# Moving six modulation groups inside one attention loop, with a reordered weight ring, another bias load and a longer tail of the first four projections

## The chip, the cores and the metric

The kernel runs on one core of a Trainium2 chip. A core has five engines that run side by side: TensorE (PE; its weight loads are shown apart as PEld), VectorE (DVE), ScalarE (ACT), GpSimd (POOL) and SyncE (SP), which here only issues transfers. The metric is device time in microseconds, a median over executions. The kernel before takes 1672.56 us (three executions, 1672.51 to 1673.75).

## The reference

One inference step of a two-layer trunk over 384 tokens (128 context tokens and 256 latent ones, model width 1024). Each layer is a gated feed-forward half step, a token mixer and a second feed-forward half step; each of these six sublayers is normed before and after and shifted, scaled and gated by "modulation" values.

```python
def adaln(cond, w, b):
    return (jax.nn.silu(cond) @ w + b)[:, None, :]
def pre_norm(x, mod, j, g):
    return rmsnorm(x, g) * (1 + mod_chunk(mod, 3 * j + 1)) + mod_chunk(mod, 3 * j)
def post_residual(x, out, mod, j, g, w):
    return x + w * mod_chunk(mod, 3 * j + 2) * rmsnorm(out, g)
def swiglu(h, w_in, w_out):
    gate, up = jnp.split(h @ w_in, 2, axis=-1)
    return (jax.nn.silu(gate) * up) @ w_out
...
    # even layer: 4 scan heads and 8 attention heads, from one projection of 4096 columns
    s_loc = jnp.where(col_ok[:, None, :], s_loc + bias[None], -jnp.inf)
    p = jax.nn.softmax(jnp.concatenate([s_loc, s_ctx], axis=-1), axis=-1)
...
    # odd layer: short gated convolution
    return (b_gate * y) @ w_out
```

The modulation weights are 2 x 1024 x 9216 floats, as large as the mixers' weights together; the kernel multiplies them on PE too, wherever there is room.

## The kernel before, in words

Activations lie transposed: 128 features by 384 tokens in a tile, eight such tiles for the model width. Every product is made of three: a float32 operand is split into a rounded high part and the rest (HH and HL of the activations, WH and WL of the weights), and PE adds high by high, low by high and high by low (`pe_half`, L405 to L407: 24 matmuls for one output tile of 128 rows). ACT writes WH (L358), DVE subtracts and writes WL (L372).

**The ring.** All weights come through RAW, a ring of six slots of 1 MB (128 x 8 x 256 floats). `ring_order` lists the tiles in the order in which SP issues them (L479); the load of a tile waits until the tile six places ahead of it in that list is free. A tile of a projection is free when DVE has written the WL of both its halves; a modulation tile (in_mod_w, multiplied straight out of RAW by `mod_pair`, L1454, two tiles and 64 matmul records at a time) when PE is through with it. SP issues strictly in list order, so a load that waits holds all behind it.

**Modulation groups.** A group is four tiles, two calls of `mod_pair`. PE writes its product into a bank (`MOD_BANK`), ACT copies the rows out (`mod_rows_out`, L601), PE turns them (`mod_turn`, L1486), ACT copies the columns out (`mod_cols_out`, L606), DVE adds the bias and forms coefficients (`coefficients`, L983 and the next). Stage "modC" has six groups (g0 to g0+5) and belongs to sublayer 1, the even mixer.

**The even mixer** (function `even` of each engine). Its input projection has 16 tiles in1[0] to in1[15], two halves (tau) each. After the first four halves (`first_four`) come tau 4 to 11, then a loop of 27 steps over 24 attention units u (8 heads, 3 query blocks). In step s PE computes the scores of unit s (L1694 to L1696), transposes the probabilities of unit s-2 (L1704), multiplies unit s-3 by the values (L1716, L1724), and then in even steps computes half tau = 12 + s/2 of the projection, in odd steps 3 to 21 a `mod_pair`. ACT and DVE do their part of the softmax and, in odd steps, the split of a half that PE will use four halves later: in step 3 and every fourth step after it (7, 11, 15, 19) DVE finishes a projection tile, which frees its slot.

**The bias.** For each head POOL loads a strip of the bias table (219 floats in each of 128 partitions, two transfers, L539) into SUMS, and adds the window mask while it spreads the strip into 6 x 64 values of BIAS (L552). SUMS also holds KP until PE has transposed it (`kout_turned`), so the first load waits for that.

**The first four halves** (`pe_four`, called by `first_four` in every sublayer, and also for outputs). DVE and ACT make the eight activation tiles one by one, and PE takes each as it is ready (h_ready, L1020), 12 matmuls for four banks (L426 to L428). The last `tail` tiles are done bank by bank (L435 to L437), so that the first bank, and with it its slot of WH and WL, is free earlier. All tiles of the tail are waited for before its first matmul. Here tail is 1.

Of the kernel before, what the change touches and what calls it, by code (L numbers as in the profile page):

```python
# [78 lines left out]
MOD_BANK = [7, 6, 7, 3, 2, 6, 5, 2, 3, 2, 3, 2, 6, 6, 7, 6, 0, 6]  # L79
# [27 lines left out]
def ring_order():  # L107
# [7 lines left out]
    for s in range(1, 6):  # L115
        kind, middle = SUBLAYERS[s][0], {3: ("modG", 4), 4: ("modI", 4)}
        order += run(f"in{s}", 0, 2) + run(BETWEEN[s - 1], 0, 4)
        if kind == "even":
            order += run(f"in{s}", 2, 6) + run("modC", 0, 2) + run(f"in{s}", 6, 7) + run("modC", 2, 4)
            order += run(f"in{s}", 7, 9) + run("modC", 4, 8) + run(f"in{s}", 9, 10)  # L120
            for q in range(4):
                order += run("modC", 8 + 4 * q, 12 + 4 * q) + run(f"in{s}", 10 + q, 11 + q)
            order += run(f"in{s}", 14, 16)
        else:
            order += run(f"in{s}", 2, IN_SLOTS[kind])
# [23 lines left out]
def trunk(nc, x_prompt, x_sample, c, state_hgrn, cache_k, cache_v, c_ctx, mod_w, mod_b, norm_pre, norm_post,  # L149
# [5 lines left out]
    with ctx:  # L155
# [68 lines left out]
        STRIP_W = 5 * RPB_W + GRID_W  # L224
        STRIP = [SUMS[:, i * STRIP_W:(i + 1) * STRIP_W] for i in range(2)]
# [281 lines left out]
        def _(pool):  # L507
# [28 lines left out]
            def bias_load(h):  # L536
                for j in range(2):
                    off = h * RPB_H * RPB_W + (5 - j) * RPB_W + NA_COLS - 1 - (GRID_W - 1)
                    pool.dma_start(STRIP[h % 2][64 * j:64 * j + 64], bass.AP(  # L539
                        tensor=b_rpb.tensor, offset=b_rpb.offset + off,  # L540
                        ap=[[1, GRID_W], [1, STRIP_W]])).then_inc(bias_landed[h % 2], 16)

            pool.wait_ge(kout_turned, 1)
            bias_load(0)
            bias_load(1)
            for h in range(HEADS_B):
                pool.wait_ge(bias_landed[h % 2], 32 * (h // 2 + 1))
                if h >= 2:
                    pool.wait_ge(s_biased, 2 * (h - 1))
                a = STRIP[h % 2]  # L550
                rows = bass.AP(tensor=a.tensor, offset=a.offset, ap=[a.ap[0], [RPB_W, 6], [1, GRID_W]])
                pool.tensor_tensor(BIAS[h % 2], rows, WINDOW[:].rearrange("p (a b) -> p a b", a=1)  # L552
                                   .broadcast_to([P, 6, GRID_W]), ALU.add).then_inc(bias_ready, 1)
                if h < HEADS_B - 2:
                    pool.wait_ge(bias_ready, h + 1)
                    bias_load(h + 2)
# [8 lines left out]
        def _(act):  # L565
# [169 lines left out]
            def even(s):  # L735
# [46 lines left out]
                g0 = first_group("modC")  # L782
                for tau in range(12):
# [7 lines left out]
                    if tau == 9:  # L791
# [5 lines left out]
                        mod_rows_out(g0)  # L797
                mod_cols_out(g0)
                act.wait_ge(proj_out, 12)
                act.dma_start(cache_v_new[0, 0].rearrange("h t d -> t h d"),  # L800
                              BV[:, 0, :].rearrange("p (h d) -> p h d", h=HEADS_B)).then_inc(v_stored, 16)
                for step in range(24 + 3):
# [21 lines left out]
                    if step % 4 == 2 and step >= 10:  # L824
                        mod_cols_out(g0 + 1 + (step - 10) // 4)
                    if step % 4 == 3 and step >= 7:
                        mod_rows_out(g0 + 1 + (step - 7) // 4)
# [1065 lines left out]
```

## Time and profile before

| | us |
|---|---|
| median of three executions | 1672.56 |
| the profiled execution, its own time | 1673.75 |
| its span in the trace | 1671.3 |
| PE busy | 1619.9 (97%) |
| DVE busy | 834.8 (50%) |
| ACT busy | 695.4 (42%) |
| POOL busy | 41.9 (3%) |

The difference between the profiled execution's time and its span lies outside of the trace. PE's busy time counts overlapping pieces of pipelined matmuls once; a matmul of 384 columns is shown as 0.34 us but the next starts 0.17 us after it. Idle time of DVE, ACT and POOL costs nothing while PE is busy; the even mixer's loop lies between 397 and 516 us of the span, the six `first_four` at about 32, 337, 643, 930, 1222 and 1376 us.

### The profile page before, as it was taken

What the parts mean: (1) busy time and instruction counts of PE and PEld (TensorE: products, weight loads), DVE (VectorE), ACT (ScalarE), POOL (GpSimd) and SP (SyncE); (2) the same over time, 40 slices, a digit from 0 to 9 for tenths busy, and PEclk for the clock granted to TensorE, in tenths of its full rate; (3) what the DMA queues carried; (4) which work ended last, traced back from release to release, by engine and by line L of the source; (5) the groups of instructions that cost most, each with busy time, mean ns of one, the idle gap of its engine ahead of it and who ended that gap; (6) DMA issues with size and microseconds to landing.
All of it is one profiled execution on the core that took longest, in us unless ns stands there. A gap on an engine that the chain in (4) does not pass through costs nothing.

```text
span 1671.3 us, 27671 instructions
## 1 busy us (share of the span) xinstructions
PE 1619.9 (97%) x11325; PEld 1577.4 (94%) x11325; DVE 834.8 (50%) x1323; ACT 695.4 (42%) x1205; POOL 41.9 (3%) x46
## 2 busy tenths in 40 slices
PE   5999999999998999999999999999999999999997
PEld 4999999999887988999999999999999999999997
DVE  5544434463456988443434744433462866343333
ACT  3433333353453456333333633334363356333332
POOL 2000000001100000000000000000000000000000
PEclk8999999999998999999999999999999999999998
DMA  9733366667983126433333633346453465333310
GB/s 326 232 126 125 126 214 221 209 202 220 282 277 101 51 89 192 140 128 127 116 128 126 202 126 125 125 135 193 136 193 126 146 203 181 126 125 119 114 45 38
DMA packets 255663, 259.83 MB, mean 155 GB/s; under 512 B 6625, under 2 KB 253826, under 8 KB 255570
## 3 DMA queue, kind: packets, MB, share of 16 engines
q1 hardware_dynamic: 249664, 251.67, 46.6%
q10 hardware_dynamic: 4978, 4.41, 0.8%
q0 software_dynamic: 928, 2.44, 0.6%
q8 instruction: 67, 1.10, 0.3%
q14 instruction: 26, 0.21, 0.0%
HBM read 255.88 MB, written 2.62 MB: 155 GB/s over the span
## 4 chain that ended last, share of the span: by engine, by line
PE 88%; DVE 7%; issue 2%; ACT 2%; POOL 1%; DMA 1%; ACTq 0%; DVEq 0%; POOLq 0%
PE bank L405 25%; PE bank L406 25%; PE bank L407 25%; PE bank L1454 3%; PE bank L1498 1%; PE bank L426 1%; PE bank L427 1%; PE bank L428 1%; DVE X L1054 1%; DVE WL L372 1%; PE bank L1724 1%; PE bank L1505 1%; DVE HL L1020 1%; ACT WH L358 1%; DVE SUMS L1310 1%
## 5 line engine op out<-in xcount | busy, mean ns | idle before, releaser
L372 DVE TENSOR_TENSOR WL<-RAW,WH 128x1024 fp32r<-128x1024 f32 (+1 forms) x335 | 401.2, 1199 | 693.4 <-ACT WH L358 692.9
L358 ACT ACTIVATE WH<-RAW 128x1024 fp32r<-128x1024 f32 (+1 forms) x344 | 358.2, 1045 | 651.3 <-PE bank L407 638.6
L405 PE MATMUL bank<-HH,WH 128*128 128x384 f32 x1664 | 562.3, 338 | 7.3 <-DVE WL L372 3.1
L406 PE MATMUL bank<-HL,WH 128*128 128x384 f32 x1664 | 559.9, 336 | 0.0
L407 PE MATMUL bank<-HH,WL 128*128 128x384 f32 x1664 | 559.8, 336 | 0.0
L405 PEld LDWEIGHTS bank<-HH,WH 128*128 128x128 f32 x1664 | 313.4, 188 | 10.3 <-DVE WL L372 3.7
L407 PEld LDWEIGHTS bank<-HH,WL 128*128 128x128 f32 x1664 | 313.4, 188 | 0.0
L406 PEld LDWEIGHTS bank<-HL,WH 128*128 128x128 f32 x1664 | 313.3, 188 | 0.0
L405 PE MATMUL bank<-AH,WH 128*128 128x384 f32 x704 | 237.3, 337 | 0.0
L406 PE MATMUL bank<-AL,WH 128*128 128x384 f32 x704 | 236.6, 336 | 0.0
L407 PE MATMUL bank<-AH,WL 128*128 128x384 f32 x704 | 236.6, 336 | 0.0
L405 PEld LDWEIGHTS bank<-AH,WH 128*128 128x128 f32 x704 | 132.4, 188 | 0.8 <-issue 0.8
L406 PEld LDWEIGHTS bank<-AL,WH 128*128 128x128 f32 x704 | 132.4, 188 | 0.0
L407 PEld LDWEIGHTS bank<-AH,WL 128*128 128x128 f32 x704 | 132.4, 188 | 0.0
L714 ACT ACTIVATE AH<-TT 128x384 f32 (+1 forms) x88 | 45.7, 520 | 64.8 <-DVE TT L1119 64.8
L426 PE MATMUL bank<-HH,WH 128*128 128x384 f32 x192 | 66.8, 348 | 4.4 <-DVE HL L1020 2.8
L1454 PE MATMUL bank<-RAW,COND 128*32 128x128 f32 x2048 | 65.7, 282 | 0.0
L428 PE MATMUL bank<-HH,WL 128*128 128x384 f32 x192 | 64.6, 337 | 0.0
L427 PE MATMUL bank<-HL,WH 128*128 128x384 f32 x192 | 64.6, 336 | 0.0
L639 ACT ACTIVATE HH<-TT,MOD,CA 128x128 fp32r<-128x128 f32 x96 | 47.5, 544 | 37.8 <-DVE TT L1006 36.3
L1454 PEld LDWEIGHTS bank<-RAW,COND 128*32 128x32 f32 x2048 | 55.8, 113 | 7.7 <-issue 6.7
L1124 DVE TENSOR_TENSOR AL<-TT,AH 128x384 f32 (+1 forms) x88 | 48.9, 555 | 13.7 <-ACT AH L714 12.7
(225 smaller groups left out, 1419.3 us busy)
## 6 DMA issues: line engine op xcount, KB each, us to landing
RAW<-in_ffn_w_in SPq DMA_DIRECT2D x88, 1024.0 KB, 5.1
RAW<-in_mod_w SPq DMA_DIRECT2D x72, 1024.0 KB, 6.7
RAW<-in_ffn_w_out SPq DMA_DIRECT2D x32, 1024.0 KB, 5.2
RAW<-in_ab_w_in SPq DMA_DIRECT2D x16, 1024.0 KB, 8.5
RAW<-in_ffn_w_out SPq DMA_DIRECT2D x16, 768.0 KB, 4.7
RAW<-in_cv_w_in SPq DMA_DIRECT2D x12, 1024.0 KB, 6.6
RAW<-in_ab_w_out SPq DMA_DIRECT2D x4, 1024.0 KB, 8.8
RAW<-in_cv_w_out SPq DMA_DIRECT2D x4, 1024.0 KB, 5.4
```

The costliest lines, as they stand in the source:

```text
L358: e.activation(WH[:, (2 * m + b) % 4, 0:nk, :], RAW[:, p, 0:nk, b * P:(b + 1) * P], ACT.Copy).then_inc(half_hi, 1)
L372: e.tensor_tensor(WL[:, k, 0:nk, :], RAW[:, p, 0:nk, b * P:(b + 1) * P], WH[:, k, 0:nk, :].bitcast(F32), ALU.subtract).then_inc(half_ready, 1)
L405: e.matmul(out, WH[:, k, kk, :], xh(kk), start=(first and kk == 0), stop=False)
L406: e.matmul(out, WH[:, k, kk, :], xl(kk), start=False, stop=False)
L407: mm = e.matmul(out, WL[:, k, kk, :], xh(kk), start=False, stop=(last and kk == nk - 1))
L426: e.matmul(outs[b], WH[:, kh[b], kk, :], HH[:, kk, :], start=False, stop=False)
L427: e.matmul(outs[b], WH[:, kh[b], kk, :], HL[:, kk, :], start=False, stop=False)
L428: e.matmul(outs[b], WL[:, kh[b], kk, :], HH[:, kk, :], start=False, stop=False)
L639: a = act.activation(HH[:, d, t0:t1], TT[:, d % 2, t0:t1], ACT.Identity, bias=MOD[:, 24 * s + d, g:g + 1], scale=CA[:, s, d, g:g + 1])
L714: act.activation(AH[:, bass.ds(i * 6 + (j + b), 1), :], TT[:, 2 + b:3 + b, :], ACT.Copy).then_inc(act_hi, 1)
L1124: dve.tensor_tensor(AL[:, at, :], TT[:, 2 + b:3 + b, :], AH[:, at, :].bitcast(F32), ALU.subtract).then_inc(act_ready, 1)
L1454: mm = pe.matmul(bank[MOD_BANK[g]][32 * strip:32 * strip + 32, at:at + P], COND[:, kk, :], RAW[:, (p0, p1)[strip // 2], kk, half], start=( ...
```

## The change

- `ring_order`: the tiles in1[2] to in1[8] now come without modulation tiles between them, then four modC tiles and one projection tile in turn.
- PE: the two `mod_pair` calls of g0 leave tau 6 and 8 and the `mod_turn` of g0 leaves tau 10. In the loop every odd step from 1 to 23 now has a `mod_pair`, so pair n comes in step 2n+1, where it came in step 2n-1 before (n from 2). Turns come in steps 6, 10, ... 26 (before 8, 12, ... 24). Banks alternate between 2 and 3.
- ACT and DVE: rows, columns and coefficients move to other steps; the coefficients of g0+4 leave the loop and come, with those of g0+5, after it.
- POOL: the bias is loaded straight into BIAS (6 rows of 64 floats per partition), from the start and not after `kout_turned`; the mask is added in place; the load for head h+1 is issued when the scores of head h-1 have their bias.
- `first_four`: tail is 2 instead of 1, in all six sublayers.

```diff
-MOD_BANK = [7, 6, 7, 3, 2, 6, 5, 2, 3, 2, 3, 2, 6, 6, 7, 6, 0, 6]
+MOD_BANK = [7, 6, 7, 3, 2, 6, 2, 3, 2, 3, 2, 3, 6, 6, 7, 6, 0, 6]
@@ ring_order
-            order += run(f"in{s}", 2, 6) + run("modC", 0, 2) + run(f"in{s}", 6, 7) + run("modC", 2, 4)
-            order += run(f"in{s}", 7, 9) + run("modC", 4, 8) + run(f"in{s}", 9, 10)
-            for q in range(4):
-                order += run("modC", 8 + 4 * q, 12 + 4 * q) + run(f"in{s}", 10 + q, 11 + q)
+            order += run(f"in{s}", 2, 9)
+            for q in range(6):
+                order += run("modC", 4 * q, 4 * q + 4) + (run(f"in{s}", 9 + q, 10 + q) if q < 5 else [])
             order += run(f"in{s}", 14, 16)
@@ gpsimd
-                    pool.dma_start(STRIP[h % 2][64 * j:64 * j + 64], bass.AP(
+                    pool.dma_start(BIAS[h % 2][64 * j:64 * j + 64], bass.AP(
                         tensor=b_rpb.tensor, offset=b_rpb.offset + off,
-                        ap=[[1, GRID_W], [1, STRIP_W]])).then_inc(bias_landed[h % 2], 16)
-
-            pool.wait_ge(kout_turned, 1)
+                        ap=[[1, GRID_W], [RPB_W, 6], [1, GRID_W]])).then_inc(bias_landed[h % 2], 16)
+
...
-                if h >= 2:
-                    pool.wait_ge(s_biased, 2 * (h - 1))
-                a = STRIP[h % 2]
-                rows = bass.AP(tensor=a.tensor, offset=a.offset, ap=[a.ap[0], [RPB_W, 6], [1, GRID_W]])
-                pool.tensor_tensor(BIAS[h % 2], rows, WINDOW[:].rearrange("p (a b) -> p a b", a=1)
+                pool.tensor_tensor(BIAS[h % 2], BIAS[h % 2], WINDOW[:].rearrange("p (a b) -> p a b", a=1)
                                    .broadcast_to([P, 6, GRID_W]), ALU.add).then_inc(bias_ready, 1)
-                if h < HEADS_B - 2:
-                    pool.wait_ge(bias_ready, h + 1)
-                    bias_load(h + 2)
+                if 1 <= h < HEADS_B - 1:
+                    pool.wait_ge(s_biased, 2 * h)
+                    bias_load(h + 1)
@@ scalar
-                        mod_rows_out(g0)
-                mod_cols_out(g0)
...
-                    if step % 4 == 2 and step >= 10:
-                        mod_cols_out(g0 + 1 + (step - 10) // 4)
-                    if step % 4 == 3 and step >= 7:
-                        mod_rows_out(g0 + 1 + (step - 7) // 4)
+                    if step % 4 == 0 and step >= 8:
+                        mod_cols_out(g0 + step // 4 - 2)
+                    if step % 4 == 1 and step >= 5:
+                        mod_rows_out(g0 + step // 4 - 1)
...
+                        mod_cols_out(g0 + 5)
@@ vector
-                    if step == 4:
-                        coefficients(g0)
-                    if step % 4 == 3 and step >= 11:
-                        coefficients(g0 + 1 + (step - 11) // 4)
+                    if step % 4 == 1 and step >= 9:
+                        coefficients(g0 + step // 4 - 2)
...
+                coefficients(g0 + 4)
                 coefficients(g0 + 5)
@@ tensor, first_four
-                                lambda kk: pe.wait_ge(h_ready, 8 * s + kk + 1), 1)
+                                lambda kk: pe.wait_ge(h_ready, 8 * s + kk + 1), 2)
@@ tensor, even
-                    if tau in (6, 8):
-                        mod_pair("modC", tau - 6)
-                    if tau == 10:
-                        mod_turn(g0)
...
-                        if u == 1:
-                            pe.wait_ge(mod_cols, g0 + 1)
...
-                    elif 3 <= step < 22:
-                        if step == 3:
+                    elif step < 24:
+                        if step == 1:
                             pe.wait_ge(proj_out, 12)
-                        mod_pair("modC", 4 + 2 * ((step - 3) // 2))
-                    if step % 4 == 0 and step >= 8:
-                        mod_turn(g0 + 1 + (step - 8) // 4)
+                        mod_pair("modC", 2 * (step // 2))
+                    if step % 4 == 2 and step >= 6:
+                        mod_turn(g0 + step // 4 - 1)
...
-                pe.wait_ge(mod_cols, g0 + 6)
+                pe.wait_ge(mod_cols, g0 + 5)
```

SP's queue in the even mixer, from the tiles behind the first four on; in_ab_w_in are the projection's tiles, in_mod_w the modulation tiles (the first row of each fence begins with in1[2]). Before:

```order
L479 DMA RAW<-in_ab_w_in 128x8x256 x4
L479 DMA RAW<-in_mod_w 128x8x256 x2
L479 DMA RAW<-in_ab_w_in 128x8x256
L479 DMA RAW<-in_mod_w 128x8x256 x2
L479 DMA RAW<-in_ab_w_in 128x8x256 x2
L479 DMA RAW<-in_mod_w 128x8x256 x4
L479 DMA RAW<-in_ab_w_in 128x8x256
```

After:

```order
L476 DMA RAW<-in_ab_w_in 128x8x256 x7
L476 DMA RAW<-in_mod_w 128x8x256 x4
L476 DMA RAW<-in_ab_w_in 128x8x256
```

Before, four modulation tiles stood ahead of in1[8]; now none does. The load that waits for in1[8]'s slot, the sixth tile behind it, was modC[8], whose pair came in step 7; now it is modC[4], whose pair comes in step 5. The same holds for in1[9] to in1[12]: modC[12], [16], [20] and then in1[14] before, modC[8], [12], [16] and [20] now.

PE at the start of the loop, in steps 1 and 2 (bank5 and bank4 take the scores of units 1 and 2, IDENT with TT is the transposition of unit 0). Before:

```order
L1694 MATMUL bank5<-BKH,BQH 128x384
L1695 MATMUL bank5<-BKL,BQH 128x384
L1696 MATMUL bank5<-BKH,BQL 128x384
L1694 MATMUL bank4<-BKH,BQH 128x384
L1695 MATMUL bank4<-BKL,BQH 128x384
L1696 MATMUL bank4<-BKH,BQL 128x384
L1704 MATMUL bank6<-IDENT,TT 128x128
```

After:

```order
L1678 MATMUL bank5<-BKH,BQH 128x384
L1679 MATMUL bank5<-BKL,BQH 128x384
L1680 MATMUL bank5<-BKH,BQL 128x384
L1444 MATMUL bank2<-RAW,COND 32x128 x32
L1678 MATMUL bank4<-BKH,BQH 128x384
L1679 MATMUL bank4<-BKL,BQH 128x384
L1680 MATMUL bank4<-BKH,BQL 128x384
L1688 MATMUL bank6<-IDENT,TT 128x128
```

A pair of modulation tiles stands between the scores of units 1 and 2; another one has come into step 23 in the same way.

PE at the end of `first_four` of the even mixer (banks 0 to 3 take the four halves). Before:

```order
L426 MATMUL bank3<-HH,WH 128x384
L427 MATMUL bank3<-HL,WH 128x384
L428 MATMUL bank3<-HH,WL 128x384
L435 MATMUL bank0<-HH,WH 128x384
L436 MATMUL bank0<-HL,WH 128x384
L437 MATMUL bank0<-HH,WL 128x384
L435 MATMUL bank1<-HH,WH 128x384
```

After:

```order
L425 MATMUL bank3<-HH,WL 128x384
L432 MATMUL bank0<-HH,WH 128x384
L433 MATMUL bank0<-HL,WH 128x384
L434 MATMUL bank0<-HH,WL 128x384
L432 MATMUL bank0<-HH,WH 128x384
L433 MATMUL bank0<-HL,WH 128x384
L434 MATMUL bank0<-HH,WL 128x384
L432 MATMUL bank1<-HH,WH 128x384
```

Activation tiles 6 and 7 are now both taken bank by bank, 24 matmuls behind one wait, where it was tile 7 alone.

## Rows read from the trace of the kernel before

**Rows 1.** The page: busy time, and the chain that ended last.
```profile
PE 1619.9 (97%) x11325; PEld 1577.4 (94%) x11325; DVE 834.8 (50%) x1323; ACT 695.4 (42%) x1205; POOL 41.9 (3%) x46
...
PE 88%; DVE 7%; issue 2%; ACT 2%; POOL 1%; DMA 1%; ACTq 0%; DVEq 0%; POOLq 0%
```

**Rows 2.** Windows; columns as in the first row.
```profile
core 0: us, PE busy (x) PEld busy (x) DVE busy (x) ACT busy (x) POOL busy (x), PEclk, DMA share, GB/s
...
416.00:440.00 24.00, 24.00 (x238) 19.99 (x236) 8.32 (x24) 11.11 (x24) 3.96 (x6) 1.00 0.90 287
...
404.70:408.20 3.50, 3.50 (x13) 3.50 (x13) 2.49 (x6) 1.64 (x4) 0.88 (x1) 0.51 1.07 358
```

**Rows 3.** Timeline of PE, tau 6 to 10; columns: start us, us, what.
```profile
371.06 1.96 PE L1454 MATMUL bank<-RAW,COND 128*32 128x128 f32 x64
...
393.69 0.51 PE L1486 MATMUL bank<-IDENT,ROWS 128*128 128x8 f32 x4
394.05 0.36 PE L1648 MATMUL bank<-WH,HH 128*128 128x256 f32 x1
```

**Rows 4.** Timeline of PE: the 24 matmuls of step 2 lie between these two.
```profile
404.37 0.33 PE L1704 MATMUL bank<-IDENT,TT 128*128 128x128 f32 x1 [1.16 <-DVE TT L1214]
...
410.38 0.32 PE L1694 MATMUL bank<-KPH,BQH 64*128 64x128 f32 x1
```

**Rows 5.** Timeline of SP: the bursts that begin when DVE frees a slot.
```profile
414.51 9.24 SPq L479 DMA_DIRECT2D RAW<-in_mod_w  x4
423.80 0.58 SPq L479 DMA_DIRECT2D RAW<-in_ab_w_in  x1
...
434.19 8.67 SPq L479 DMA_DIRECT2D RAW<-in_mod_w  x4
...
453.67 7.98 SPq L479 DMA_DIRECT2D RAW<-in_mod_w  x4
...
472.34 9.32 SPq L479 DMA_DIRECT2D RAW<-in_mod_w  x4
```

**Rows 6.** DMA issues: second transfer of the bursts at 414.51 and 434.19; KB, us to landing.
```profile
RAW<-in_mod_w SPq DMA_DIRECT2D x1, 1024.0 KB, 7.6
...
RAW<-in_mod_w SPq DMA_DIRECT2D x1, 1024.0 KB, 10.5
```

**Rows 7.** Timeline of PE: the pairs of steps 5, 9, 13 and 17.
```profile
421.37 1.95 PE L1454 MATMUL bank<-RAW,COND 128*32 128x128 f32 x64
...
440.48 1.74 PE L1454 MATMUL bank<-RAW,COND 128*32 128x128 f32 x56
...
459.26 1.95 PE L1454 MATMUL bank<-RAW,COND 128*32 128x128 f32 x64
...
479.27 1.95 PE L1454 MATMUL bank<-RAW,COND 128*32 128x128 f32 x64
```

**Rows 8.** Timeline of PE and DVE, steps 23 to 25.
```profile
508.64 0.52 PE L1704 MATMUL bank<-IDENT,TT 128*128 128x128 f32 x3 [0.52 <-ACT SQ L811]
...
512.41 0.55 PE L1704 MATMUL bank<-IDENT,TT 128*128 128x128 f32 x3 [2.35 <-DVE TT L1214]
...
511.45 0.17 DVE L983 TENSOR_TENSOR MOD<-MOD,PAR 128x16 f32<-128x16 f32 x1
```

**Rows 9.** Timeline of PE and DVE, end of `first_four` of sublayer 2, and first half after it in sublayer 1.
```profile
658.45 0.37 PE L426 MATMUL bank<-HH,WH 128*128 128x384 f32 x1
...
660.58 0.34 PE L435 MATMUL bank<-HH,WH 128*128 128x384 f32 x1
...
663.88 0.44 PE L405 MATMUL bank<-HH,WH 128*128 128x384 f32 x1 [0.71 <-DVE WL L372]
...
659.79 0.56 DVE L1020 TENSOR_TENSOR HL<-TT,HH 128x384 fp32r<-128x384 f32 x1 [1.47 <-ACT TT L645]
...
357.95 0.41 PE L405 MATMUL bank<-HH,WH 128*128 128x384 f32 x1 [1.22 <-DVE BQL L1154]
```

**Rows 10.** DMA queues between 386 and 394 us: kind, packets, MB, share of 16 engines.
```profile
q10 hardware_dynamic: 1040, 0.26, 14.9%
```

More of the change, by code:

```diff
@@ L223, in trunk @@
         KP = SUMS[:, 0:512].rearrange("p (a b) -> p a b", a=4)
-        STRIP_W = 5 * RPB_W + GRID_W
-        STRIP = [SUMS[:, i * STRIP_W:(i + 1) * STRIP_W] for i in range(2)]
         AT0 = 3 * W15 + 1408
@@ L780, in gate_sigmoids @@
                     act.activation(z, z, ACT.Sigmoid).then_inc(sig_done, 1)
-                g0 = first_group("modC")
                 for tau in range(12):
@@ L801, in even @@
                               BV[:, 0, :].rearrange("p (h d) -> p h d", h=HEADS_B)).then_inc(v_stored, 16)
+                g0 = first_group("modC")
                 for step in range(24 + 3):
@@ L1656, in even @@
                 mod_turn(between(s))
-                g0 = first_group("modC")
                 for tau in range(4, 12):
@@ L1677, in even @@
                 pe.wait_ge(kout_ready, 1)
+                g0 = first_group("modC")
                 for step in range(24 + 3):
```

## The prediction

> **What bounds the kernel now.** I read the page first: PE is busy 97% of the span and has 88% of the chain that ended last [rows 1]; no other engine is over 50%. So time is gained only where PE idles or works below full clock, and any new wait of PE is paid in full. Then the waits of PE by stage, the windows, and the timelines of PE, DVE, ACT, SP and of the transfers around each edit. In the loop of the even mixer PE has no gap at all over long stretches (24.00 us busy in 24.00, while the transfer engines have a share of 0.90) [rows 2]; its gaps lie only at the loop's two ends [rows 4, 8]. The other small gaps are behind each `first_four` [rows 9].
>
> **The two pairs and the turn that leave the projection.** PE is busy throughout tau 4 to 11, so what leaves there is gained: a pair takes 1.96 us as a row, 1.88 start to next start (the last matmul's end overlaps), and the turn 394.05 - 393.69 = 0.36 [rows 3]. 2 x 1.88 + 0.36 = **-4.1 us**. ACT and DVE lose no time by it: they are idle more than half of this stage, and their splits wait for PE there.
>
> **The same work inside the loop.** One pair now stands in step 1, in front of the wait of 1.16 us for the first probabilities [rows 4]; it fills that wait: 1.88 - 1.16 = +0.7. Behind that wait the clock was granted at 0.51, the 1.2 GHz level, for some 3.5 us [rows 2]: the transposition at 404.37 and the 24 matmuls behind it end at 410.38, 6.0 us, where 24 matmuls take 2 x (660.58 - 658.45) = 4.3 at full clock [rows 4, 9]. Less 0.1 for the transposition this is 1.6 us, and I take it as saved because the wait in front of it is filled: -1.6. The other pair stands in step 23, where PE waits 0.52 and then 2.35 us for the last softmax [rows 8]: 2.87 us of idle cover 1.88, so it costs nothing. The turn of g0 in the loop costs its +0.4. The coefficients of g0+4 stood on DVE just ahead of the last softmax (0.3 us for the two instructions that begin with the row at 511.45) [rows 8] and ACT's row copy just ahead of the last split; both go away there: -0.5. Behind the loop DVE waits for PE for several us, which hides the two coefficients moved there. Together **-1.0 us**.
>
> **The ring.** This is the term that decides. In steps 3, 7, 11, 15 (and 19) DVE frees the slot of a projection tile, and SP's burst starts at that moment: 414.51, 434.19, 453.67, 472.34 [rows 5]. Before, the first two tiles of the burst were needed four steps later, and PE never waited. Now they are needed two steps later, by the pairs that stand where those of steps 5, 9, 13 and 17 stand: 421.37, 440.48, 459.26, 479.27 [rows 7]. That leaves 6.9, 6.3, 5.6 and 6.9 us. A pair needs both tiles. The second is issued about 0.5 us behind the first (estimate, one issue takes 0.58 [rows 5]) and lands 7.6 us after its issue, or 10.5 where bias transfers are under way [rows 6]. So it is there 8.1 us after the burst begins, or 11.0. Waits: 8.1 - 6.9 = 1.2; 11.0 - 6.3 = 4.7 (the new order issues the load of head 4 behind the scores of unit 8, again beside this burst); 8.1 - 5.6 = 2.5; 1.2; and for step 21 the mean of the three undisturbed ones, 1.6. Sum **+11.2 us**. The waits add up: a wait of PE delays the next scores, and with them the next split and the next burst, by as much, so no slack is carried over. Ends: 0 if the transfers were twice as fast as the rows, 5 x 4.7 = 23 if all five met the bias. Without the bias in the second, 8.
>
> **The tail of 2.** Tile 7 is ready at 659.79 + 0.56 = 660.35 [rows 9], and tile 6 was begun at 658.45. Now both wait for tile 7: PE idles from 658.45 to 660.40, then has 24 matmuls (4.26 by the two starts 658.45 and 660.58) instead of 12 from 660.58 on. The end moves from 662.71 to 664.66, by 1.95. Against it the first slot is free earlier relative to the end, and the wait of 0.71 behind (for WL) goes: free at 660.40 + 1.1, then 1.05 for ACT and 1.2 for DVE (the page's means for L358 and L372), ready at 663.8, before PE wants it. Net +1.2. I take the same for sublayers 3, 4 and 5, which show this pattern, and 1.95 - 1.22 = +0.7 for sublayer 1 [rows 9]. The first sublayer, which is paced otherwise, I leave at nothing. 4 x 1.2 + 0.7 = **+5.5 us**; ends 0 and 6 x 1.95 = 12.
>
> **The bias load.** Slack, so nothing: the load for head h+1 is issued five steps ahead of its first use, some 24 us, against 5.5 us to land (section 6 of the page) and 1 us on POOL. It now has 768 pieces of 256 B per head. Pieces of this size take 14.9% of 8 us x 16 engines / 1040 = 18 ns each [rows 10], 0.9 us of all 16 engines per head of 14.5 us, on a share of 0.90 [rows 2]: it fits. Upper end: it lengthens the other four bursts as well, which is in the 23 us above. The Trainium skill (DMA: Bandwidth & Descriptors, Specifications) speaks against this edit: below 512 B a transfer does not reach line rate. Taken as half the rate of the weight tiles, the 197 KB of a head would be about 1.2 us instead of 0.9, and the sum would not move, as it stands in slack.
>
> **Sum.** -4.1 - 1.0 + 11.2 + 5.5 = +11.6. Against the profiled execution's own 1673.75 that is 1685.4; its span of 1671.3 would be about 1683. That execution is 1.2 us above the median, which is no part of the change, so for the median 1672.56 + 11.6 = **1684.2 us**, 0.7% slower.
>
> **The rivals.**
>
> *Clock.* The waits also lower PE's clock. One wait of 1.16 us was followed by 0.51 [rows 2, 4], while those of 1.22 and 0.71 us [rows 9] were not, so it doesn't follow every wait. There would be ten new waits, five of about 2 us. Six of them at 1.6 us each: 1684.2 + 9.6 = 1693.8. The Trainium skill (TensorE: Matmul & The Clock Gate, Part 1) has a throttled clock as the default, which activity of PE releases; by that rule the longest waits are the likeliest to be followed by 1.2 GHz, which is this rival.
>
> *The ring in time.* The tiles land before they are wanted: because the splits of these steps come earlier (ACT has no row copy ahead of them any more), or the transfers go faster with nothing ahead of them. Against it: the bursts before also began on idle queues. It would take 1.2 to 4.7 us each. Then only the tail counts: 1672.56 - 5.1 + 5.5 = 1673.0, no change.
>
> *Faster.* If besides the tail of 2 pays for itself, which it does when PE's wait behind the tail is longer than the delay of 1.95 us, only the gains stay: 1672.56 - 5.1 = 1667.5. The point that decides is tile 7: it must be ready less than 0.7 us after tile 6 is begun, and it came 1.9 us after.
>
> *The gap is not filled.* The 1.2 GHz stretch at the start of the loop comes anyway (it may be due to the thin score matmuls): 1.6 us more, 1685.8; within the forecast.
>
> **How the numbers follow.** Forecast with its own range of 1679 to 1689: 0.58. Clock: 0.20. Ring in time: 0.13. Faster: 0.09. A change of under 0.2% (3.3 us) can't be told from none. Faster by more than that takes the last case, 0.09; same the third, most of it, 0.12; slower the rest, 0.79. The range from 1674.5 to 1694 leaves out the faster case, most of the ring in time, and the end of the clock case.
>
> **What would show it.** The steps right: PE's pair rows (L1444 in the new numbering) in steps 5, 9, 13, 17 and 21 carry a wait on a transfer of RAW, 1 to 5 us each, and none in steps 1, 3, 7; SP issues five tiles in one burst; the wait of 1.16 us at the loop's start is gone; PE waits about 2 us for HL ahead of the last eight groups of each `first_four` and no longer for WL behind it; the stage of tau 4 to 11 is 4.1 us shorter. Wrong: a pair in step 5 that starts at once, a granted clock below 1.00 over a good part of the loop, or PE waiting for the scores' bias.

## The result, and the profile after

The changed kernel took 1703.51 us (median of four executions, 1703.18 to 1704.05) against 1672.53 for the kernel before, measured beside it. Over all 23 executions of it that were taken, from 1695.55 to 1707.76 us, the median is 1701.63. The ratio, 1.0174 with a 95% interval of 1.0155 to 1.0193, goes with the latter: +29 us. The forecast was 1684.2 with a range up to 1694. The sign was right, the size was not: +29 instead of +12.

Its profiled execution has a span of 1694.0 us, less than most of its executions take. I therefore took a second one, of 1704.8 us ("changed, again" below), and read both. The page after (busy time and the chain, against [rows 1]; then the software queue, which carries the bias):

```profile
PE 1630.7 (96%) x11325; PEld 1586.9 (94%) x11325; DVE 835.4 (49%) x1323; ACT 695.5 (41%) x1205; POOL 45.7 (3%) x46
...
q0 software_dynamic: 1184, 3.11, 2.0%
...
PE 83%; DVE 8%; DMA 3%; issue 2%; ACT 2%; POOL 1%; ACTq 0%; SPq 0%; DVEq 0%; POOLq 0%
```

PE is busy 10.8 us longer with as many instructions (x11325), and lost 5 points of the chain to the others, 2 of them to transfers. Longer busy time for the same work points to the clock. The waits of PE (us in total, times, longest) of the changed kernel:

```profile
PE bank L432 <- DVE HL L1011: 10.8, 6, 1.9
PE bank L1444 <- DMA RAW<-in_mod_w: 10.6, 5, 4.3
```

Neither row exists before. L1444 is the pair (was L1454), L432 the first matmul of the tail (was L435). In the timeline of PE, the gains come first: the projection stage ends, the wait at the loop's start is gone, the pair stands there, and the burst of SP begins in step 3 as it was forecast.

```profile
391.41 0.32 PE L1678 MATMUL bank<-KPH,BQH 64*128 64x128 f32 x1
...
396.97 0.32 PE L1444 MATMUL bank<-RAW,COND 128*32 128x128 f32 x4
...
399.57 0.33 PE L1688 MATMUL bank<-IDENT,TT 128*128 128x128 f32 x1
...
408.14 5.22 SPq L476 DMA_DIRECT2D RAW<-in_mod_w  x4
```

Where the kernel before waited 1.16 us and then had the clock at 0.51 [rows 2, 4], there is no bracket and no stretch at half clock (window 400.00:403.50 below). Then come the waits for tiles, each at the head of a pair, in steps 5, 7, 13, 17 and 19 (a row shows only the first few of a pair's 64 matmuls):

```profile
416.38 0.38 PE L1444 MATMUL bank<-RAW,COND 128*32 128x128 f32 x5 [1.31 <-DMA RAW<-in_mod_w]
...
427.26 0.44 PE L1444 MATMUL bank<-RAW,COND 128*32 128x128 f32 x4 [1.70 <-DMA RAW<-in_mod_w]
...
462.09 0.44 PE L1444 MATMUL bank<-RAW,COND 128*32 128x128 f32 x4 [4.33 <-DMA RAW<-in_mod_w]
...
487.79 0.38 PE L1444 MATMUL bank<-RAW,COND 128*32 128x128 f32 x5 [1.39 <-DMA RAW<-in_mod_w]
...
498.81 0.44 PE L1444 MATMUL bank<-RAW,COND 128*32 128x128 f32 x4 [1.84 <-DMA RAW<-in_mod_w]
```

The first of them is the forecast to a tenth: the burst began at 408.14, the pair was ready to go at 415.07, 6.9 us later, and waited 1.31 where 1.2 was forecast. What the forecast had left out stands in the windows (columns as in [rows 2]) at the loop's start and behind those waits:

```profile
400.00:403.50 3.50, 3.50 (x22) 3.50 (x21) 2.73 (x6) 1.16 (x4) 1.33 (x2) 1.00 0.29 56
...
416.30:422.00 5.70, 5.62 (x86) 5.04 (x87) 2.16 (x5) 2.16 (x5) 0.00 (x0) 1.00 1.07 199
...
427.20:433.00 5.80, 5.74 (x74) 4.52 (x74) 2.69 (x6) 1.17 (x2) 0.84 (x2) 0.73 0.56 188
...
462.00:470.50 8.50, 8.41 (x75) 5.86 (x76) 2.73 (x7) 0.26 (x2) 1.32 (x2) 0.50 1.13 308
...
498.80:504.50 5.70, 5.69 (x74) 4.54 (x74) 2.59 (x6) 0.97 (x2) 0.00 (x0) 0.72 0.65 209
```

Behind the waits of 1.31 and 1.39 us the clock stayed at 1.00 (I show the first). Behind 1.70 and 1.84 it was granted at 0.73 and 0.72 for some 5.7 us, which is half clock (1.2 GHz) for about half the window and costs 1.6 us; behind 4.33 it was 0.50 for 8.5 us, which costs 4.2. Together 7.4 us. In steps 9 and 21, where the forecast had a wait each, there is none. The tail in sublayer 2 of the changed kernel shows the same, with its place:

```profile
674.74 0.42 PE L432 MATMUL bank<-HH,WH 128*128 128x384 f32 x1 [1.87 <-DVE HL L1011]
...
675.87 0.35 PE L432 MATMUL bank<-HH,WH 128*128 128x384 f32 x1
676.33 0.53 PE L434 MATMUL bank<-HH,WL 128*128 128x384 f32 x1
...
678.57 0.53 PE L432 MATMUL bank<-HH,WH 128*128 128x384 f32 x1
...
679.51 0.34 PE L432 MATMUL bank<-HH,WH 128*128 128x384 f32 x1
...
680.93 0.42 PE L402 MATMUL bank<-HH,WH 128*128 128x384 f32 x1
```

The matmuls start at full speed behind the wait, go to 0.53 us from about 1.5 us on, and are back at 0.34 some 3 us later. A tail of 24 matmuls takes 4.4 us to the end of its last one without such a stretch and 6.0 with it (4.6 and 6.2 to the half behind it).

### The profile page after: what moved, and what is told of

It reads as the page before. It is cut to its first block, busy times and chain, and to the rows that moved or that the text cites. A ratio compares the mean times of both kernels' runs of the same rounds, so it can differ in the third digit from the quotient of the medians.

```text
span 1694.0 us, 27671 instructions
## 1 busy us (share of the span) xinstructions
PE 1630.7 (96%) x11325; PEld 1586.9 (94%) x11325; DVE 835.4 (49%) x1323; ACT 695.5 (41%) x1205; POOL 45.7 (3%) x46
## 4 chain that ended last, share of the span: by engine, by line
PE 83%; DVE 8%; DMA 3%; issue 2%; ACT 2%; POOL 1%; ACTq 0%; SPq 0%; DVEq 0%; POOLq 0%
PE bank L402 24%; PE bank L404 23%; PE bank L403 23%; DMA RAW<-in_mod_w 3%; PE bank L1444 2%; DVE X L1045 1%; DVE HL L1011 1%; PE bank L1488 1%; DVE OUTF L1041 1%; PE bank L1495 1%; DVE WL L369 1%; PE bank L432 1%; PE bank L1708 1%; PE bank L434 1%; PE bank L433 1%
## 5 line engine op out<-in xcount | busy, mean ns | idle before, releaser
L402 PE MATMUL bank<-HH,WH 128*128 128x384 f32 x1664 | 561.7, 338 | 2.2 <-ACT MIX L664 2.2
L404 PE MATMUL bank<-HH,WL 128*128 128x384 f32 x1664 | 559.4, 336 | 0.0
L403 PE MATMUL bank<-HL,WH 128*128 128x384 f32 x1664 | 559.4, 336 | 0.0
L1444 PE MATMUL bank<-RAW,COND 128*32 128x128 f32 x2048 | 70.4, 294 | 10.7 <-DMA RAW<-in_mod_w 10.6
L1444 PEld LDWEIGHTS bank<-RAW,COND 128*32 128x32 f32 x2048 | 60.2, 118 | 18.8 <-issue 17.8
L423 PE MATMUL bank<-HH,WH 128*128 128x384 f32 x168 | 58.3, 347 | 4.1 <-DVE HL L1011 2.6
L425 PE MATMUL bank<-HH,WL 128*128 128x384 f32 x168 | 56.6, 337 | 0.0
L424 PE MATMUL bank<-HL,WH 128*128 128x384 f32 x168 | 56.5, 337 | 0.0
```

The costliest lines, as they stand in the source:

```text
L402: e.matmul(out, WH[:, k, kk, :], xh(kk), start=(first and kk == 0), stop=False)
L403: e.matmul(out, WH[:, k, kk, :], xl(kk), start=False, stop=False)
L404: mm = e.matmul(out, WL[:, k, kk, :], xh(kk), start=False, stop=(last and kk == nk - 1))
L423: e.matmul(outs[b], WH[:, kh[b], kk, :], HH[:, kk, :], start=False, stop=False)
L424: e.matmul(outs[b], WH[:, kh[b], kk, :], HL[:, kk, :], start=False, stop=False)
L425: e.matmul(outs[b], WL[:, kh[b], kk, :], HH[:, kk, :], start=False, stop=False)
```

## The experiments

Each kernel was timed beside the kernel before. All changes in us are the ratio's times 1672.5. In short diffs, "-" and "+" are against the kernel named. In the first four the change is taken apart.

**Tail alone.** Against the kernel before:

```
-                                lambda kk: pe.wait_ge(h_ready, 8 * s + kk + 1), 1)
+                                lambda kk: pe.wait_ge(h_ready, 8 * s + kk + 1), 2)
```

> The kernel before with one edit: the last two k-steps of each first_four stand behind both tiles (tail 2 instead of 1). My forecast priced this at +5.5 us in all (1.2 for each of sublayers 2 to 5, 0.7 for sublayer 1). Theory 'the wait lowers the clock': sublayers whose tail waits near 1.9 us also run its 24 matmuls at 6.0 instead of 4.4 us, so 2.8 each in place of 1.2; with 0.7 for sublayer 1 and two to four such sublayers +7.5 to +12 us. Rival 'it pays for itself': 0.

Measured: 1.0044 (1.0029 to 1.0059), +7.4 us. From the start of the 60 matmuls ahead of the tail to the first half behind it, sublayers 2 to 5 took 16.1 us each before; now 17.3, 18.9, 17.3 and 18.9. So the delay by the order is 1.2, four times, exactly as worked out, and two of the four carry 1.6 more by the clock. (In time the interval, 4.8 to 9.9 us, holds the forecast's 5.5 too; it is the trace that shows the slow stretches.) Sublayer 1 has the forecast +0.7 (17.3 against 16.6).

**Bias load alone** (with POOL's waits and order of issue as in the change).

```
-                    pool.dma_start(STRIP[h % 2][64 * j:64 * j + 64], bass.AP(
+                    pool.dma_start(BIAS[h % 2][64 * j:64 * j + 64], bass.AP(
...
-                        ap=[[1, GRID_W], [1, STRIP_W]])).then_inc(bias_landed[h % 2], 16)
+                        ap=[[1, GRID_W], [RPB_W, 6], [1, GRID_W]])).then_inc(bias_landed[h % 2], 16)
```

> The kernel before with one edit: the bias rows come straight from DRAM in 768 pieces of 256 bytes per head, in the new issue order; ring order and pairs as before, so the weights have their four steps of slack. My forecast: 0. Theory 'the pieces slow the weight stream': a head's pieces take about 3 us of all 16 transfer engines (1184 packets and 2.0% against 928 and 0.6%), the stream at a share of 0.90 has no room for that, and waits of PE come even with four steps of slack: +4 to +10 us, all inside the loop. Theory 'ring distance alone': 0, since the slack of four steps covers it.

Measured: 1.0002 (0.9988 to 1.0015), no change. Yet the transfers did get slower. Queues and issues between 397 and 521 us, first of the kernel before, then with the bias load alone:

```profile
q1 hardware_dynamic: 30247, 30.49, 76.4%
q0 software_dynamic: 528, 1.20, 5.0%
...
RAW<-in_mod_w SPq DMA_DIRECT2D x16, 1024.0 KB, 7.7
```

```profile
q1 hardware_dynamic: 29580, 29.82, 73.7%
q0 software_dynamic: 720, 1.70, 17.2%
...
RAW<-in_mod_w SPq DMA_DIRECT2D x16, 1024.0 KB, 11.3
```

A tile takes 11.3 us instead of 7.7 to land, and no pair waits, because it is needed four steps after its issue. That slack is what the new ring order takes away.

**Moved pairs alone** (everything of the change but the tail and the bias load).

```
-            order += run(f"in{s}", 2, 6) + run("modC", 0, 2) + run(f"in{s}", 6, 7) + run("modC", 2, 4)
...
+            order += run(f"in{s}", 2, 9)
+            for q in range(6):
+                order += run("modC", 4 * q, 4 * q + 4) + (run(f"in{s}", 9 + q, 10 + q) if q < 5 else [])
...
-                        mod_pair("modC", 4 + 2 * ((step - 3) // 2))
+                        mod_pair("modC", 2 * (step // 2))
```

> The kernel before with the moved modulation pairs, the new ring order, banks, row copies and coefficients; the old strip load of the bias and the old tail stay. My forecast without bias traffic and tail: -5.1 + 8 = +3 us, with waits of 1.2 to 2.5 us in steps 5, 9, 13, 17, 21. Theory 'ring distance alone explains the loop': the loop is 17 us longer with the waits as in the changed kernel, the sum about +11. Theory 'the pieces slow the stream': the waits are 1 us and less, none above 2.5, the sum between -5 and +3.

Measured: 1.0060 (1.0042 to 1.0077), +10.0 us. The waits were 1.3, 3.3, 2.6, 1.3 and 2.4 us, in all (row of the waits):

```profile
PE bank L1451 <- DMA RAW<-in_mod_w: 10.9, 5, 3.3
```

So the ring distance alone costs 10.9 us, with the old bias load. Of the three numbers that I had set down, this is "ring distance alone". Both of the other texts had the waits too low.

**Moved pairs with four steps.** As the moved pairs alone, but with another ring order, in which C6, not C4, stands behind the slot that is freed in step 3:

```
-            order += run(f"in{s}", 2, 9)
-            for q in range(6):
-                order += run("modC", 4 * q, 4 * q + 4) + (run(f"in{s}", 9 + q, 10 + q) if q < 5 else [])
-            order += run(f"in{s}", 14, 16)
+            order += run(f"in{s}", 2, 8) + run("modC", 0, 2) + run(f"in{s}", 8, 9)
+            for q in range(5):
+                order += run("modC", 2 + 4 * q, 6 + 4 * q) + run(f"in{s}", 9 + q, 10 + q)
+            order += run("modC", 22, 24) + run(f"in{s}", 14, 16)
```

> As the moved modulation pairs alone, but the ring order gives the tiles back their four steps: in7, C0, C1, in8, C2 to C5, in9, C6 to C9, and so on, so that C6 (needed in step 7) is the tile behind the slot freed in step 3. If the distance of two steps costs the waits, this has none in the loop and only the gains stay: -5 us (4.1 from the projection, 1.0 inside the loop), about 1667.5. If the gaps at the loop's ends don't fill (the 1.2 GHz stretch comes anyway), -3.5. If it stays above the kernel before, the waits are not from the distance.

Measured: 1667.10 us, 0.9964 (0.9950 to 0.9977), -6.0 us. It is faster than both kernels. No pair waits in the loop, and PE is busy in all of it at full clock (window of this kernel):

```profile
396.00:504.00 108.00, 108.00 (x1232) 90.74 (x1230) 52.97 (x144) 52.02 (x117) 9.76 (x14) 1.00 0.88 278
```

It shows one gain that no sum had. The kernel before waits 0.52, 2.35 and 0.58 us at the loop's end and then runs at half clock, granted 0.56 between 516.0 and 521.4; here the second wait is 1.00 and the clock stays at 1.00. The 24 matmuls behind the loop, before and with four steps:

```profile
516.79 4.80 PE L1744 MATMUL bank<-MIX 128*128 128x128 f32 x24 [0.76 <-issue]
```

```profile
508.25 2.92 PE L1735 MATMUL bank<-MIX 128*128 128x128 f32 x24
```

The next four put the parts together again. Apart, they sum to 10.0 + 7.4 + 0.3 = 17.7 us, where the whole has 29.

**Moved pairs and bias load.**

> The changed kernel with the old tail: moved pairs, ring order and the 256-byte bias load together. Apart, the two measured +10.0 and +0.3 us, and the tail +7.4, in sum +17.7, where all three together are +29. Theory 'the pieces take room only where the ring has none': the missing 11 us are the bias on top of the two-step ring, so this is +20 to +22. Rival 'the tail does it, by the clock' or 'it is not one pair of edits': +10 to +13.

Measured: 1.0122 (1.0103 to 1.0140), +20.4 us. The waits rose from 10.9 to 16.1, and moved: those of steps 5, 9, 13 and 17 are joined by steps 7 and 19, and that of step 21 is gone.

```profile
PE bank L1444 <- DMA RAW<-in_mod_w: 16.1, 6, 5.4
```

**Moved pairs and tail.**

> The changed kernel with the old strip load of the bias. Theory 'bias on the two-step ring': plain sum, 10.0 + 7.4 = +17 us. Rival (tail and moved pairs raise each other's price): +26 or more, as the changed kernel.

Measured: 1.0140 (1.0122 to 1.0157), +23.4 us, where the plain sum is 17. Neither text hit it. The waits are nearly as without the tail (11.6 us in the loop). What differs is the clock: three slow pairs (3.3 to 3.6 us instead of 1.95) where the moved pairs alone had two. The slow tails are two, as with the tail alone (now in sublayers 1 and 5, there in 3 and 5). Whether the tail brings this about, or one profiled execution differs so from the next, these runs don't tell: the strips issued late (below) have three slow pairs too, with no tail.

**All of the change, four steps.**

> The changed kernel with the ring order that gives the tiles four steps; new bias load and tail of 2 stay. Theory 'all the loss in the loop hangs on the distance of two steps': -6.0 + 0.3 + 7.4 = +2 us, no wait of a pair on RAW in the loop. If the pieces do harm in themselves once pairs stand in each odd step: +6 or more, with waits beside the bias loads.

Measured: 1.0036 (1.0022 to 1.0049), +6.0 us. No wait in the loop, with the new bias load beside it (window of this kernel):

```profile
398.00:506.00 108.00, 108.00 (x1230) 90.75 (x1229) 53.74 (x145) 52.24 (x117) 13.97 (x18) 1.00 1.02 284
```

The time is the one set down for harm by the pieces, the trace is not. The tails cost 0.7, 2.8, 2.8, 1.2 and 2.8 us in sublayers 1 to 5, three of them at half clock for a while, 10.3 in all; with the -6.0 of the pairs and the +0.3 of the bias that is +4.6, and the interval reaches from 3.7 to 8.2.

**Changed, again.**

> The changed kernel itself, a second profiled execution beside the others on one chip: +29 us if it is as before. Its executions lay further apart than those of the kernel before (1696 to 1708). If the transfers decide, the waits of the pairs in the loop differ between the two traces by several us; if the clock, the waits agree and the granted clock differs.

Measured: 1.0175 (1.0151 to 1.0199). In this second trace the waits are 1.4, 1.3, 5.3, 4.7, 1.3 and 1.7 us:

```profile
PE bank L1444 <- DMA RAW<-in_mod_w: 15.7, 6, 5.3
```

So the two traces of one kernel differ by 5.1 us in the waits for tiles, and by 0.6 in the clock inside the loop: about half of the 10.8 us between them is waits, and inside the loop the transfers decide, not the clock.

The last seven ask why the clock falls, and what in the bias load costs.

**Moved pairs, strips issued late.** Against the moved pairs alone:

```
-                if h < HEADS_B - 2:
+                if 1 <= h < HEADS_B - 1:
                     pool.wait_ge(bias_ready, h + 1)
-                    bias_load(h + 2)
+                    pool.wait_ge(s_biased, 2 * h)
+                    bias_load(h + 1)
```

> The moved pairs alone with the old strip rows (2.8 KB each, 54.8 KB an issue), but each load issued at the point at which the changed kernel issues it (head h+1 behind the scores of head h-1). Moved pairs alone waited 10.9 us for tiles in the loop, with the new bias load 16.1. Theory 'the small pieces cost the time' (552 ns for a row's six pieces against 232 ns for a strip row): waits of 10 to 13 us, time +9 to +12. Rival 'the later issue does it, by meeting more bursts': waits near 16 us, time near +20.

Measured: 1.0079 (1.0059 to 1.0098), +13.2 us, waits of 10.7. The later issue isn't what raises the waits; the pieces are. (The clock of the loop is 4.3 us dearer than with the moved pairs alone, three slow pairs instead of two; the intervals of the two times overlap. A strip's row is 876 B, 54.8 KB over 64 rows, not the 2.8 KB of my text, and a packet of the trace holds several pieces, so its nanoseconds per row don't stand; the shares do.) Queue q0 between 397 and 521 us, with six heads in each, first of this kernel, then of the moved pairs with the new bias load:

```profile
q0 software_dynamic: 384, 0.67, 3.6%
```

```profile
q0 software_dynamic: 576, 1.18, 18.0%
```

18.0% of 124 us is 22.3 us of all 16 engines, 3.7 per head; the strips need 3.6% of 124 / 6 = 0.74. That isn't because other transfers slow the pieces: in the first trace of the changed kernel, between 401.8 and 408.1 us, one head's load has the engines to itself, and takes 61.0% of 6.3 us, 3.8:

```profile
q0 software_dynamic: 96, 0.20, 61.0%
```

**Moved pairs, no bias after head 1** (heads 2 to 7 use the first two heads' rows again, so part of the output differs).

> The moved pairs alone, and only the bias of heads 0 and 1 is loaded (heads 2 to 7 use those rows again, so that part of the output differs). My sum had 8 us of waits without bias in the bursts (1.2, 2.1, 2.5, 1.2, 1.6), 10.9 were measured with the strips. If the transfers of the bias lengthen the bursts: waits of about 8 us, time +4 to +7. If the ring distance alone sets them: 10.9 us and +10.

Measured: 1.0047 (1.0030 to 1.0063), +7.9 us. The wait of step 9 fell from 3.3 to 2.1 us, as my sum without bias had it (8.1 - 6.3 = 1.8), but that of step 13 rose from 2.6 to 3.9, and the sum stayed at 10.8. So the strips add nothing to the waits in sum; the distance sets them, as the second text had it. The loop is 118.8 us long against 119.3, and the intervals of the two times overlap.

**Moved pairs, filled.** Matmuls of no use ahead of the waits, so that PE is busy there:

```
+                for i in range(fill):
+                    strip = i % 4
+                    pe.matmul(bank[MOD_BANK[g]][32 * strip:32 * strip + 32, 0:P], COND[:, i // 4 % KD, :], IDENT[:],
+                              start=True, stop=True)
                 pe.wait_ge(raw_landed[p0], 16 * (uses0 + 1))
...
+                        mod_pair("modC", 2 * (step // 2), fill={5: 40, 9: 104, 13: 80, 17: 40, 21: 76}.get(step, 0))
```

> The moved pairs alone, with matmuls of no use (identity into the bank that the pair is about to overwrite) ahead of the waits of steps 5, 9, 13, 17 and 21: 40, 104, 80, 40 and 76 of 30.5 ns, as long as the waits were (1.3, 3.3, 2.6, 1.3, 2.4 us). Theory 'the idle time lowers the clock': the pair behind stays at 1.95 us each time, the loop (step 1 pair to step 23 pair) falls from 119.3 to 116 us, the time is 3 us below the moved pairs alone (about +7 against the kernel before). Rival 'the clock falls for another reason (the thin matmuls, the hot chip)': pairs of 3.0 and 3.4 us remain and the time is as before this edit, +10 or more.

Measured: 1.0163 (1.0143 to 1.0183), +27 us. This was my mistake: one such matmul is two of the rows counted in a pair (x64 for 32 matmuls), so the fillers lasted twice as long as the waits and pushed all that follows. As a test of fillers it decides nothing. Its trace has three stalls of 2.63, 1.99 and 2.17 us inside pairs, in which PE waits for nothing that the profile shows, and behind two of them the clock fell (granted 0.60 and 0.54 over the next 3.7 us; 1.00 behind the one of 1.99). The first:

```profile
445.83 0.97 PE L1455 MATMUL bank<-RAW,COND 128*32 128x128 f32 x25 [2.63 <-issue]
```

**Moved pairs, filled by half** (20, 52, 40, 20, 38).

> As the moved pairs with fillers, at half their number (20, 52, 40, 20, 38): each of these matmuls stands as two of 30.5 ns in the trace, so the first try filled twice the waits and pushed the tiles' users late. Now they last 1.2, 3.2, 2.4, 1.2, 2.3 us, about the waits. Idle-time theory: pairs behind them at 1.95 us, loop 116 us in place of 119.3, time 3 us below the moved pairs alone (+10), about +7. Rival (the clock falls whatever PE does there): loop 119 and time +10 or more.

Measured: 1.0083 (1.0069 to 1.0096), +13.9 us. The time is the rival's, and so is the loop, 119.5 us from the first pair to the last; the clock is not. Rows of PE behind the fillers of step 9, and windows over the loop, of this kernel:

```profile
437.59 0.30 PE L1455 MATMUL bank<-RAW,COND 128*32 128x128 f32 x2 [0.33 <-DMA RAW<-in_mod_w]
...
441.99 0.38 PE L1455 MATMUL bank<-RAW,COND 128*32 128x128 f32 x5 [2.67 <-issue]
...
395.00:517.00 122.00, 118.21 (x1568) 99.67 (x1568) 52.66 (x143) 51.70 (x117) 9.73 (x14) 1.00 0.73 229
```

and the same window of the moved pairs alone:

```profile
399.00:521.00 122.00, 111.09 (x1229) 93.44 (x1229) 52.65 (x143) 51.87 (x117) 9.73 (x14) 0.97 0.73 229
```

The granted clock over the loop is 1.00 instead of 0.97, and each pair takes 1.95 us but for the stall. The 3.4 us that this gives back are lost again: 2.67 by one stall inside a pair in which PE waits for nothing that the profile shows, and fillers and waits together are 11.3 us where the waits were 10.9.

**Tail, filled, in three forms.** The tail alone, with such matmuls ahead of the tail's wait in sublayers 1 to 5. First 58 of them behind a wait for ACT's copy of the modulation rows, then 28 of them there, then 28 into bank 7, which needs no wait:

```
+            if fill:
+                fill()
             for kk in order[len(order) - tail:]:
                 ready(kk)
```

> The tail of 2 alone, with 58 such matmuls (1.8 us) ahead of the wait of the last 24 matmuls in sublayers 1 to 5. Idle-time theory: no tail of 6.0 us is left (all 4.4), each first_four costs +1.2 (+0.7 in sublayer 1), in all +5.5 us against the kernel before, where the tail alone measured +7.4. Rival: two or more of the tails stay at 6.0 and the time at +7.4 or more.

> The tail of 2 with 28 fillers (56 of 30.5 ns, 1.7 us) ahead of the wait of 1.87 us in sublayers 1 to 5. Idle-time theory: no tail of 6.0 us is left, each first_four costs +1.2 (+0.7 in sublayer 1), time +5.5 or less against the kernel before. Rival: tails of 6.0 us remain in two or more sublayers and the time is +7.4 or more.

> The tail of 2 with the same 28 fillers (1.7 us), now into a bank that no engine uses then, so that they need no wait: in the run before they stood behind ACT's copy of the modulation rows and waited 1.5 or 3.0 us for it, which spoiled the test. Idle-time theory: the fillers begin at once, the wait behind them is 0.2 us, all tails in sublayers 1 to 5 take 4.4 us, each first_four costs +1.2 (+0.7 in sublayer 1), +5.5 us or less in all. Rival: two or more tails stay at 6.0 us, and the time at +7.4 or more.

Measured: 1.0182 (1.0160 to 1.0203), 1.0116 (1.0100 to 1.0131) and 1.0034 (1.0021 to 1.0048). The first was too long by the same mistake; the second waited 1.5 or 3.0 us for ACT's copy in each sublayer, and the first stood behind the same wait. So they don't decide. The third does. Timeline of PE in its sublayer 3:

```profile
946.45 1.74 PE L1516 MATMUL bank<-IDENT,COND 128*32 128x128 f32 x56
...
948.39 0.41 PE L437 MATMUL bank<-HH,WH 128*128 128x384 f32 x1 [0.21 <-DVE HL L1022]
...
953.01 0.42 PE L405 MATMUL bank<-HH,WH 128*128 128x384 f32 x1
```

4.6 us from the tail's first matmul to the half behind, where the tail alone had 6.2 in that sublayer. In all five sublayers the price is now +0.7, +1.2, +1.2, +1.2, +1.2: 5.5 us, and the time +5.7. With PE kept busy there the tail costs what my sum said; without, the clock comes on top. The times alone don't tell the two apart, as the intervals of +5.7 and +7.4 overlap. The traces do: no slow tail in five with the fillers, against 13 in 25 in the five traces with a tail of 2 and none.

## Why the prediction was wrong

The account of the loop, from the pair in step 1 to the pair in step 23 in each trace, against the 105.05 us that the ring with four steps takes:

| kernel | us | waits for tiles | the rest, clock |
|---|---|---|---|
| moved pairs, four steps | 105.05 | 0 | 0 |
| all of the change, four steps | 105.05 | 0 | 0 |
| moved pairs alone | 119.33 | 10.9 | 3.4 |
| moved pairs and tail | 123.68 | 11.6 | 7.0 |
| moved pairs and bias load | 126.47 | 16.1 | 5.3 |
| moved pairs, strips issued late | 123.42 | 10.7 | 7.7 |
| changed, first trace | 123.37 | 10.6 | 7.7 |
| changed, again | 129.01 | 15.7 | 8.3 |

Step by step:

- *The two pairs and the turn leave the projection, -4.1.* Right: from the first half behind `first_four` of sublayer 1 (357.95 before [rows 9], 356.87 after) to the first scores (397.04 before, 391.41 after) the stage is 39.09 - 34.54 = 4.55 us shorter.
- *Inside the loop, -1.0.* Right in the parts that it names: the wait of 1.16 and the stretch at 0.51 are gone. It left out the half clock at the loop's end, 3.4 us (from a granted 0.74 in 4.0 us and 0.56 in 5.4), which is gone as well in both kernels with four steps. From the first scores to the half behind the loop the kernel with four steps takes 120.12 us, the one before 124.31: -4.2. That the time of this kernel, -6.0, is still near the -5.1 is in part luck: in its trace the even mixer is 8.7 us shorter, but the span only 7.0. In both traces of the changed kernel the half clock behind the loop is there again.
- *The ring waits, +11.2.* Right in size as the ring's own price: 10.9 with the old bias load, 10.6 and 15.7 in the two traces of the changed kernel. The places are right only with the old bias load, steps 5, 9, 13, 17 and 21. In all three traces with the new one steps 7 and 19 wait too and step 21 does not; step 9 was to have 4.7 and had none in the first trace of the changed kernel and 5.3 in the second. A wait in step 7 was ruled out by the forecast's own signs.
- *The tail, +5.5.* Right as the price of the order: 0.7 and 1.2 in each sublayer, shown by the run with the free filler.
- *The bias load: "slack, so nothing".* This step failed, for the loop with two steps. A head was priced at 0.9 us of all 16 engines, by 18 ns for a piece of 256 B, from pieces on another queue [rows 10], which are those of a store (`out` from SQ, 256 KB) and not of a load. It takes 3.7 us: 22.3 us x 16 engines / (6 x 768 pieces) = 77 ns each. Where tiles have four steps it costs nothing, also in time (bias alone, +0.3). On the two-step ring it adds 5.2 us of waits and, with the clock behind them, 10 us of time (20.4 - 10.0, each known to 3 us). With the tail in both kernels it adds less, 29.1 - 23.4 = 5.7 us, and the first trace of the changed kernel has no more waits than those without it; so its size here is 6 to 10 us. The slack of the bias itself was real; the weight stream, which it runs beside, had none left, and I had put that only into the upper end of the ring's range.
- *The clock, left out of the sum.* This is the larger failure. I held it as a rival at 0.20, at 9.6 us. In the second trace it is 8.3 us in the loop and 1.6 in each of three tails, 13 together; the moved pairs filled by half and the tail with the free filler show that it goes when PE has work in the waits. Not each wait is followed by it. Over the loops of seven traces (the changed kernel twice, and the five kernels with the moved pairs, two steps and no fillers), the pair behind a wait was slow in none of 15 cases of 1.2 to 1.4 us, in 9 of 12 of 1.6 to 2.6, and in all 10 above 3. Ahead of a tail, waits of 1.87 us were followed by it in one to three of sublayers 2 to 5. [Rows 2, 4] had shown the price of one (1.6 us), and I took the waits of 1.22 and 0.71 [rows 9] as evidence against it although my own forecast waits were longer than these.

My sum with the waits and the clock of the second trace, and -5.1 and 5.5 as forecast: -5.1 + 15.7 + 8.3 + 5.5 + 4.8 = +29.2. The span of that execution was 33.5 us longer than before, so this leaves 4 us; that +29.2 is also the median's +29.3 is chance. Its other slow stretches, behind the loop and in the turnovers between sublayers, cost some 5 us more than those of the kernel before. Why these come in one kernel and not in another I did not test.

The rivals. *Clock* was the truth in kind and, with the bias on top, too small. *The ring in time* and *Faster* are out: the waits are there, and tile 7 came 1.87 us late. *The gap is not filled* is out by the window at the loop's start.

The Trainium skill (TensorE: Matmul & The Clock Gate, "HAM oscillation — how this bites in real kernels") tells of a kernel in which the wait for each transfer lets the gate throttle again, so that the next work starts cold. The traces agree for the ten waits above 3 us; behind the 15 of 1.2 to 1.4 us the clock stayed. The Trainium skill's rule that transfers under 512 B do not reach line rate (DMA: Bandwidth & Descriptors, Specifications) pointed the right way: I had weighed it as 1.2 us per head, and the trace has 3.7.

## What to carry to other kernels

When a load order is rewritten, count for each tile the steps between the freeing of its slot and its use, before and after: here two steps fewer cost 10.9 us, and giving them back turned +10 us into -6. Price new waits of TensorE with the half clock behind them (here 1.6 us behind three in four of those of 1.6 to 2.6 us, up to 4 behind longer ones), unless other work fills them. A transfer in small pieces that is harmless beside a stream with slack (+0.3 us) is not so beside one without it (+6 to +10 us): test such edits together.

## What the runs showed of the hardware that I had not expected

- A piece of 256 B loaded on the queue that POOL issues takes 77 ns of an engine in the loop, and 80 ns (61.0% of 6.3 us x 16 / 768) with no other transfer beside it; one stored on ACT's hardware queue takes 18 ns [rows 10]. Whether the queue or the direction makes the difference was not tested.
- Behind a wait of 1.87 us the half clock began only 1.5 us into the work and lasted 3 us; behind one of 4.33 it was there at once and for over 8 us.
- With extra unrolled matmuls PE stalled in the middle of a pair ("issue"): once for 2.67 us with half of the fillers, three times for 2.0 to 2.6 us with all of them. The cause is open.
- The same waits can cost very different amounts of clock: with 10.7 to 11.6 us of waits in the loop, 3.4, 7.0 and (twice) 7.7 us in four traces.
